# A hybrid attention and pooling layer: attention weights as the stationary operand, gates by token, tabulated instruction orders, loads in one queue

### What does this kernel compute?

```python
z = _rms(x, norm_w) @ w_in        # 1024 -> 2304: q 512 | k 128 | v 128 | g_a 512 | u 512 | g_p 512
q, k = _rms(q per head), _rms(k per head)          # 8 query heads, 2 key heads, of 64
s = q . k / 8, valid for 0 <= q_pos - k_pos <= 128  # blocks of 128 queries against 2 blocks of keys
p = softmax([s, sink])[..., :-1]
attn = p @ v
d = trailing mean of u over 2 / 4 / 8 / 16 positions, minus u
pool = (d @ w_pool per group) * pool_scale
y = x + concat(attn * silu(g_a), pool * silu(g_p)) @ w_out     # 1024 -> 1024
```

### What was edited?

1. The weighted sums: P (key by query, of one head) is the stationary operand, and V with a column of ones beside it is moved, so that a block's result is query by (head, 64 values and a denominator). The reciprocal is VectorE's, of 8 values a token. After the gate's multiplication a new step transposes the block on TensorE (`tr`) and VectorE copies it out (`te`).
2. The attention gates are projected by token: hT stationary, four weight groups moved (`ga`).
3. The order of each engine and the PSUM bank of each TensorE step are written out in tables. Blocks with keys in the same tile come ahead of a tile's first block; 15 matmuls on ones (`warm`) stand among the first transposes.
4. Halo rows, sample rows, the second tile's rows, the second constants and both weight matrices come by the GpSimd queue in one list.
5. Four buffers hold the residual rows; the sums are written in place and stored from there.

```diff
+LOADS = [('w', 2), ('c', 0), ('w', 0), ('x', 9), ('x', 4), ('w', 3), ('w', 1), ('w', 4), ('x', 5), ('w', 6), ('w', 5),
+         ('wp', 0), ('x', 6), ('x', 7), ('w', 7), ('x', 8), ('w', 8), ('wo', 0), ('wo', 1), ('wo', 2), ('wo', 3),
+         ('wo', 4), ('wo', 5), ('wo', 6), ('wo', 7)]
+ORDER = {
+    "PE": """
+        warm.0.6 xt.0@0 warm.1.5 xt.1@1 warm.3.5 xt.2@2 warm.5.4 xt.3@3 z1.0.5@0 z.0.5 z1.0.0@1 z.0.0 z1.0.1@2
...
+        out1.2.3.1@0 out.2.3.1 out1.3.0.0@2 sc.3.7 out.3.0.0 tr.3.2@3 pv.3.6 out1.3.0.1@1 out.3.0.1 pv.3.7
+        out1.3.1.0@0 out.3.1.0 out1.3.1.1@2 out.3.1.1 tr.3.3@3 out1.3.2.0@1 out.3.2.0 out1.3.2.1@0 out.3.2.1
+        out1.3.3.0@2 out.3.3.0 out1.3.3.1@3 out.3.3.1
...
+        Vall = sb("Vall", [128, TOK // 128 + 1, 2, 66], BF16)
...
+                if kind == "warm":
+                    pe.wait_ge(s_ones, 1)
+                    for _ in range(step[2]):
+                        h.matmul(BS[:, 0:512].rearrange("p (r c) -> p r c", r=4), onesb[:],
+                                 onesb[:].unsqueeze(1).to_broadcast([128, 4, 128]), start=True, stop=True)
...
+                    for k in range(4 * half, 4 * half + 4):
+                        ins = h.matmul(bank[:].rearrange("p (c d) -> p c d", c=4), hT[t % 2][:, k, b * 128:(b + 1) * 128],
+                                       win[:, GA0:GA0 + 4, k, :], start=(k == 0), stop=(k == 7))
...
-                    for hh in range(2):
-                        hp = slice(64 * hh, 64 * hh + 64)
-                        h.matmul(BDEN[hp, :], onesb[:, 0:64], pt[:, hh], start=(pc == 0), stop=(pc == 1),
-                                 tile_position=(0, 64 * hh))
-                    for hh in range(2):
-                        hp = slice(64 * hh, 64 * hh + 64)
-                        ins = h.matmul(BPV[hp, :], Vall[:, blk + pc, 64 * hh:64 * hh + 64], pt[:, hh],
-                                       start=(pc == 0), stop=(pc == 1), tile_position=(0, 64 * hh))
+                    for c in range(4):
+                        for hh in range(2):
+                            at = 512 * (c // 2) + 65 * (2 * (c % 2) + hh)
+                            ins = h.matmul(BO[:, at:at + 65], pt[:, hh, c * 128:(c + 1) * 128],
+                                           Vall[:, t * 4 + bi + pc, hh, 0:65], start=(pc == 0 and c % 2 == 0 and hh == 0),
+                                           stop=(pc == 1), skip_group_check=True)
+                elif kind == "tr":
+                    pe.wait_ge(s_mixa, nth[("eb", step[1], step[2])])
+                    bank_free(pe, step)
+                    for c in range(4):
+                        ins = h.transpose(half_bank(step)[:, c * 128:(c + 1) * 128], mixt[:, c * 128:(c + 1) * 128], identb)
+                    ins.then_inc(s_fill, 1)
...
-                elif kind == "el":
-                    i = nth[step]
-                    act.wait_ge(s_den, i)
-                    h.activation(out=rden[:], in_=rden[:], func=AF.Ln).then_inc(s_rlog, 1)
-                    act.wait_ge(s_rlog, i)
-                    h.activation(out=rden[:], in_=rden[:], func=AF.Exp, scale=-1.0).then_inc(s_rden, 1)
...
+                elif kind == "eb":
+                    h.tensor_tensor(out=rd, in0=heads[:, :, :, 64], in1=esink8[:].rearrange("p (n e) -> p n e", n=2),
+                                    op=ALU.add).then_inc(s_den, 1)
+                    dve.wait_ge(s_den, i)
+                    h.reciprocal(out=rd8[:], in_=rd8[:]).then_inc(s_rden, 1)
+                    dve.wait_ge(s_rden, i)
...
+                    h.tensor_tensor(out=og[:].rearrange("p (n e d) -> p n e d", n=2, e=4), in0=heads[:, :, :, 0:64],
+                                    in1=rd.unsqueeze(3).to_broadcast([128, 2, 4, 64]), op=ALU.mult).then_inc(s_oT, 1)
+                elif kind == "te":
+                    h.tensor_copy(out=mixT[step[1] % 2][:, 0:4, b * 128:(b + 1) * 128],
+                                  in_=half_bank(label)[:, 0:512].rearrange("p (c q) -> p c q", c=4)).then_inc(s_dve, 1)
...
                 elif kind == "eb":
...
+                    if i > 1:
+                        was = [st for st in orders["POOL"] if st[0] == "eb"][i - 2]
+                        pool.wait_ge(s_fill, C.filled[("tr", was[1], was[2])])
+                    h.tensor_tensor(out=mixt[:], in0=og[:], in1=sga[:, b, :], op=ALU.mult).then_inc(s_mixa, 1)
```

More of the change, by code:

```diff
@@ L91, in is_qk @@
 def is_qk(j):
     return j == K or Q0 <= j < GA0
[L95 to L164, removed]
@@ L188, in project @@
[L188 to L214, removed]
@@ L217, in output @@
[L217 to L234, removed]
@@ L237, in row_transpose @@
[L237 to L255, removed]
@@ L258, in weighted @@
[L258 to L265, removed]
-def attention_block(line, t, b, base):
-    first, every, second, lag = BLOCKS[t]
-    time = base + first + every * b
-    line.later(time, scores, t, 2 * b)
-    line.later(time + second, scores, t, 2 * b + 1)
-    line.later(time + lag, weighted, t, b)
@@ L304, in gates @@
-def gates(line, t):
-    if t == 1:
-        line.on("ACT", line.now + MISC["sgs"], "sgs")
-    for j in GATES:
-        project(line, t, j)
-        if t == 2 and j == GP0 + 1:
-            sample_merge(line)
-        if t == 2 and j == GA0 + 1:
-            sample_output(line)
-def attention(line, t):
-    nxt, prv, base = t + 1, t - 1, line.now
-    outs = [(prv, b, nh) for b in range(4) for nh in range(2)]
-    if nxt < NTILE:
-        line.on("POOL", max(base + 0.2, line.pool_free), "uh", nxt)
-    else:
-        outs += [(t, b, nh) for b in range(4) for nh in range(2)]
-    for b in range(4):
-        attention_block(line, t, b, base)
-        if t + 2 < NTILE:
-            rows_in(line, XFIRST[t + 2] + b, base + ROWS[3][0] + ROWS[3][1] * b)
-    if t == 1:
-        sample_in(line, base)
-    if t == 2:
-        line.on("SP", base + 1.0, "oldp")
-        for i in range(8):
-            line.on("SP", base + 2.0 + 4.0 * i, "old", i)
-    for j in BESIDE[t]:
-        if j is not None:
-            project(line, nxt, j)
-        else:
-            output(line, *outs.pop(0))
-    line.flush()
@@ L343, in small @@
-def small(line, kind, *rest):
-    line.take_bank(kind, *rest)
-    line.pe(TOOK["small"], kind, *rest)
-    line.on("DVE", line.now + 0.25, kind, *rest)
-    line.on("SP", line.now + 1.2, kind, *rest)
-    line.read_out(line.now + 1.1, kind, *rest)
-def sample_scores(line, hh):
-    line.take_bank("ssc", hh)
-    line.pe(0.5, "ssc", hh)
-    line.on("ACT", line.now + 0.25, "ssc", hh)
-    line.read_out(line.now + 0.9, "ssc", hh)
-    line.on("DVE", line.now + 1.0, "ssc", hh)
-def sample_merge(line):
-    line.take_bank("sden")
-    line.take_bank("sx")
-    line.pe(2.4, "spv")
-    line.on("DVE", line.now + 0.25, "sepi")
-    line.read_out(line.now + 1.5, "sden")
-    line.read_out(line.now + 1.5, "sx")
@@ L369, in sample_in @@
-def sample_in(line, base):
-    line.later(base + MISC["snk"], small, "snk")
-    line.later(base + MISC["snu"], small, "snu")
-    for a in range(2):
-        line.later(base + MISC["kt"] + 3 * a, small, "kt", a)
-        line.later(base + MISC["hist"] + 3 * a, small, "hist", a)
-    for g in range(4):
-        line.on("DVE", base + MISC["spl"] + 0.2 * g, "spl", g)
-        line.later(base + MISC["spp"] + g, pool_proj, SMP, g)
-    line.later(base + MISC["ssc"], sample_scores, 0)
-    line.later(base + MISC["ssc"] + 1, sample_scores, 1)
@@ L383, in make_order, with parse @@
-def make_order():
-    line = Line()
-    startup(line)
-    for t in range(1, NTILE):
-        if t == LAST:
-            line.on("SP", line.now + 1, "fin_kv")
-            line.later(line.now + 5, small, "fin_u")
-        gates(line, t)
-        attention(line, t)
-    return line
+def parse(text):
+    out, banks = [], {}
+    for word in text.split():
+        word, _, bank = word.partition("@")
+        kind, *rest = word.split(".")
+        step = (kind, *(int(x) if x.isdigit() else x for x in rest))
+        out.append(step)
+        if bank:
+            banks[step] = [int(x) for x in bank]
+    return out, banks
@@ new lines, with __init__ @@
+class Banks:
+    def __init__(self, banks, pe_order):
+        self.of, self.before = {}, {}
+        held = [None] * NBANK
+        for step in pe_order:
+            if step not in banks:
+                continue
+            kind = step[0]
+            if kind == "spv":
+                labels = [("sden",), ("sx",)]
+            else:
+                labels = [({"z1": "z", "out1": "out", "ga1": "ga"}.get(kind, kind), *step[1:])]
+            for label, i in zip(labels, banks[step]):
+                self.of[label], self.before[label], held[i] = i, held[i], label
@@ L419, in __init__ @@
         for st in orders["ACT"]:
-            if (st[0] == "z" and not is_qk(st[2])) or st[0] in ("ssc", "nrm"):
+            if (st[0] == "z" and not is_qk(st[2])) or st[0] in ("ssc", "nrm", "ga"):
                 self.by_act[st] = len(self.by_act) + 1
```

(179 more changed lines are left out.)

241 lines of the change are left out of this document (122 added, 119 removed).

### Where does the old version spend its time?

One profiled execution on the slowest core, in us unless ns is written; L12 is line 12 of the kernel. 1 busy time (PEld: TensorE's weight loads), 2 busy tenths in 40 slices (PEclk: granted clock), 3 DMA queues, 4 the chain that ended last, 5 costly groups with the idle time before them and its releaser, 6 DMA issues.

```text
span 280.5 us, 5092 instructions; the slowest of 8 cores (276.9 to 280.5 us)
## 1 busy us (share of the span) xinstructions
PE 254.2 (91%) x1639; PEld 119.7 (43%) x1639; DVE 157.7 (56%) x236; ACT 166.7 (59%) x282; POOL 84.0 (30%) x84
## 2 busy tenths in 40 slices
PE   4349859989896999999999999999999999999995
PEld 1245424543342484455355445443533444333342
DVE  1562463349558773427978984235557434178852
ACT  3435797979798855287768443335876633465410
POOL 0610000015788685000135581000235740004110
PEclk9999988999999999999999998899999999999999
DMA  6999999391003999600440113025513740045133
GB/s 155 283 171 210 223 216 156 131 289 42 0 0 40 145 238 242 163 0 11 141 154 5 65 49 124 2 70 227 192 70 117 244 150 6 1 162 214 75 152 150
DMA packets 11450, 35.66 MB, mean 127 GB/s; under 512 B 2000, under 2 KB 2672, under 8 KB 11281
## 3 DMA queue, kind: packets, MB, share of 16 engines
q1 hardware_dynamic: 7871, 27.04, 28.3%
q0 software_dynamic: 3264, 8.00, 18.2%
q10 hardware_dynamic: 290, 0.30, 0.6%
HBM read 34.66 MB, written 11.21 MB: 163 GB/s over the span
## 4 chain that ended last, share of the span: by engine, by line
PE 72%; DVE 7%; ACT 5%; issue 5%; DMA 4%; POOL 4%; SPq 0%; DVEq 0%; ACTq 0%; POOLq 0%
PE B L692 37%; PE B L770 16%; DMA xb<-xh 4%; PE B L687 3%; PE BS L724 3%; PE B L652 3%; PE BDEN L740 3%; POOL pta L1161 2%; PE BPV L744 2%; DVE hn L972 2%; POOL ptb L1161 1%; PE B L673 1%; PE B L702 1%; DVE dT L1014 1%; PE B L714 1%
## 5 line engine op out<-in xcount | busy, mean ns | idle before, releaser
L692 PE MATMUL B<-hT,win 128*128 128x512 bf16 x544 | 129.2, 385 | 0.9 <-DVE hT L979 0.5
L692 PEld LDWEIGHTS B<-hT,win 128*128 128x128 bf16 x544 | 52.0, 99 | 63.3 <-issue 8.8
L770 PE MATMUL B<-wout,mixT 128*128 128x512 bf16 x256 | 60.5, 380 | 0.0
L1172 POOL TENSOR_TENSOR mixT<-rden,sga 128x512 bf16<-128x512 f32 x16 | 22.3, 1396 | 105.2 <-DVE rden L1055 105.2
L1041 DVE TENSOR_TENSOR PT<-PT,cstf 128x1024 bf16<-128x1024 bf16 x32 | 26.9, 841 | 24.1 <-ACT PT L936 24.1
L936 ACT ACTIVATE PT<-BS 128x1024 bf16<-128x1024 f32 x32 | 32.7, 1021 | 10.9 <-PE BPV L744 8.7
L1161 POOL TENSOR_TENSOR pta<-uT 128x527 f32<-128x527 f32 x16 | 18.6, 1164 | 67.0 <-ACT uT L899 46.8
L770 PEld LDWEIGHTS B<-wout,mixT 128*128 128x128 bf16 x256 | 23.7, 98 | 29.7 <-issue 4.4
L972 DVE SCALAR_TENSOR_TENSOR hn<-xb,st,nwb_s 128x1024 bf16<-128x1024 f32 x16 | 21.4, 1338 | 9.6 <-ACT st L871 8.6
L652 PE MATMUL B<-cstf,hn 128*128 128x128 bf16 (+1 forms) x144 | 12.6, 240 | 9.9 <-DVE hn L972 9.7
L1074 DVE TENSOR_TENSOR ysb<-B,xr 128x512 f32<-128x512 f32 x24 | 16.4, 685 | 9.1 <-PE B L770 8.7
(11 more groups left out here) (123 smaller groups left out, 285.7 us busy)
## 6 DMA issues: line engine op xcount, KB each, us to landing
xb<-xh SPq DMA_DIRECT2D x16, 512.0 KB, 9.5
y<-ysb SPq DMA_DIRECT2D x15, 512.0 KB, 2.9
xr<-xh SPq DMA_DIRECT2D x12, 512.0 KB, 4.4
win<-w_in POOLq DMA_DIRECT2D x9, 512.0 KB, 24.2
wout<-w_out POOLq DMA_DIRECT2D x8, 256.0 KB, 11.2
nks<-ck SPq DMA_DIRECT2D x3, 256.0 KB, 4.8
nvs<-cv SPq DMA_DIRECT2D x3, 256.0 KB, 4.8
ysb<-xh SPq DMA_DIRECT2D x1, 512.0 KB, 12.7
```

Source lines behind the costliest of these rows:

```text
L692: ins = h.matmul(bank[:, 0:T], win[:, j, k, :], H[:, k, 0:T], start=(k == 0), stop=(k == 7))
L770: ins = h.matmul(bank[:], mixT[src % 2][:, m, b * 128:(b + 1) * 128], wout[:, m, nh * 512:(nh + 1) * 512], start=(m == 0), stop=(m == 7))
L1172: h.tensor_tensor(out=mixT[t % 2][:, 0:4, b * 128:(b + 1) * 128], in0=rden[:].rearrange("p (c q) -> p c q", c=4), in1=sga[:, :, b * 128:(b ...
```

### How long did it take before?

| | |
|---|---|
| time, median of 3 runs | 282.89 us (282.79 to 300.69) |
| profiled execution, span of its slowest core | 280.5 us (its cores 276.9 to 280.5) |
| TensorE busy | 254.2 us, 91% |
| VectorE, ScalarE, GpSimd busy | 157.7, 166.7, 84.0 us |
| mean granted TensorE clock, cores | 0.988 to 0.994 |
| DMA queues in the first 60 us | weights (q0) 4.85 MB written, 51.0% of 16 engines; rows (q1) 6.87 MB, 35.9% |

### What did the forecast say?

TensorE was taken to bound the kernel, busy 254.2 of 280.5 us; 2 us less work, 2 us less early idling and 4 us less later idling sum to 8 us, near 275 us, 267.5 to 282 in 8 of 10 cases.

### Did it help?

The kernel now needs 1.2% more time.

The changed kernel takes 286.38 us (285.16 to 287.63), the kernel before 283.51 us on the same chips. The ratio is 1.0118, interval 1.0071 to 1.0165: slower by about 1.2%, where 275 us was forecast. The ratio is taken from fast executions alone, and the 283.51 us is a median over four executions of the kernel before, one of which ran in a slower state (300.69 us); the median of the other three is 282.89 us.

The account below looks back on a forecast made before the run.

Parts of the forecast that it names:

- loads in order of use and the new orders can fill these holes: 4 us: TensorE's idling at 30 to 40 us (3 us) and 75 to 100 us (3.3 us), with neighbours: 4 us less.
- take away nothing that TensorE is seen to wait for: Buffers for residual rows: claimed to remove no wait seen on TensorE, with no time counted for them.
- The strongest risk I named: Path from weighted sum to output, misjudged by 1 us in each of 16 blocks: about 289 us; slower given 0.09.
- the forecast 8 us: Whole kernel: 2 us less TensorE work, 2 us less from 10 to 20 us, 4 us of later idling filled.
- The work of the weighted sums: TensorE's weighted sums: 14.1 us before, 6 to 11.5 after plus 3.6 for transposes; net 0 to 4 us less, say 2.
- The warming matmuls: First projection, 10 to 20 us: should save 1.6 us lost to half speed after idling; 2 us given for this stretch.
- Logarithm and exponential off ScalarE: ScalarE: 16 of 624 ns each twice leave it, 20 us in all, helping fill TensorE's later idle stretches.

### Why was the prediction wrong?

The forecast was 275 us, faster by 2.8%: less TensorE work for 2 us, warming matmuls and earlier dense work for 2 us, and 4 us of idling filled by new orders and by loads in order of use. The kernel took 286.4 us, 1.012 of the kernel before: slower by 1.2%.

The main cause is the order of the loads in SyncE's queue. The change put four residual loads (2 MB), and a load that waits for the sample rows, ahead of the third tile's rows; the kernel before had issued those rows first. The first row block landed 20.8 us after its issue, ScalarE, which works in order, stood before it, and TensorE waited 10.2 us in one piece for the exponential behind it. With the third tile's four row loads put ahead of both and nothing else changed, the kernel took 277.8 us in one comparison and 275.1 us in another (0.981 and 0.974 of the kernel before). The Trainium skill, in "PSUM — Partial Sum Buffer", section "Engine vs sequencer instructions", calls ScalarE's queue a strict FIFO; the trace agrees, with the exponential at 80.86 us behind a row step that had stood 11.5 us.

**The step that failed** is "loads in order of use and the new orders can fill these holes: 4 us". I took the words for the fact. The list in the GpSimd queue is in order of use; SyncE's order, which was in the diff too, is not: its first two entries are the residuals and then one row block, and the next entry waits for the sample rows. The residuals were first read at 87.8 us, while ScalarE came to the row block at 67.6 us. The sum had no term for what a load issued later costs. The residual buffers, of which the forecast said that they "take away nothing that TensorE is seen to wait for", were put at nothing; but filling four of them (2 MB) ahead of the rows, where the kernel before filled two behind them, is what made the rows late.

The strongest risk I named was another: 1 us in each of 16 blocks on the longer way from weighted sum to output. Its time, 289 us (16 us on 275 make 291), came near the measured one by a mechanism that did not act: the transposes of the attention blocks waited 1.1 us for GpSimd in all.

With the loads in order the holes were filled nearly as forecast. With the row loads first and without the warming matmuls the profiled span was 274.1 us against 280.5 in the kernel before. TensorE's idling went from 280.5 - 254.2 = 26.3 us to 274.1 - 251.4 = 22.7 us, 3.6 us less, and its busy time from 254.2 to 251.4 us, 2.8 us less. (Over the cores whose matmul records are all there, the idling is 24.8 to 26.3 us in the kernel before and 20.7 to 24.7 us in this one.) Together that is 6.4 of the forecast 8 us. So the 4 us hung on an order of loads that the changed kernel did not have.

**The clock after the wait** was not in the sum. After the 10.2 us of idling TensorE ran some 4.5 us at 1.2 GHz (four matmuls of 512 columns in 1.71 instead of 0.86 us), 2.2 us more.

**The work of the weighted sums** was right in kind and undersized. A block took 1.01 us for its eight half-array matmuls (0.34 + 0.22 + 0.22 + 0.23); it now takes twice 0.25 us for sixteen of 65 columns, 31 ns each with their stationary operands, and 0.22 us for the transposes. Over 16 blocks that is 16.2 against 11.5 us, 4.6 us less, at best: 0.25 and 0.22 are the shortest pieces in the chain of the changed kernel, which also has 0.35 us for eight of them and up to 0.40 us for transposes. Counting what each of these matmuls adds to TensorE's busy time in the two traces, it is 16.45 against 12.91 us, 3.5 us less. The forecast was "0 to 4 us less, say 2"; its own figures (14.1 us before, 6 to 11.5 and 3.6 after) go from 1.0 us more to 4.5 us less. The half clock in the first 128-column matmuls of the V projection is gone as well (136 of them 10.4 us before, 8.6 after).

**The warming matmuls** (20, not 15: 6 + 5 + 5 + 4) were given 1.6 us. They do raise the clock, but in the slowest core's trace the time is waited away at once, for the second weight group; without them the kernel with rows first took 275.7 us against 275.1 with them, no difference by the intervals. Without them the first eight 512-column matmuls took 3.57 us instead of 1.89, at half clock, and the wait behind them 0.57 us instead of 2.30.

**Logarithm and exponential off ScalarE** were to free 20 us there. ScalarE is busier instead, 175.9 us against 166.7: the new order changes between Silu and the exponential more often, with 35 loads of a function table, 1.28 us each, where there were 15, 25.7 us more. What this costs the kernel as a whole no run here shows.

**How the 20.8 us of that load divide.** In the trace of the changed kernel the four residuals landed at 64.0, 67.9, 71.2 and 75.1 us and the row block behind them at 79.0. With the four row blocks first, the first of them landed at 64.0 us; with this one alone first, it landed at 63.7 us, 8.9 us after its issue. So the place behind four residuals made up some 15 of the 20.8 us. That four loads cost so much hangs on the other queue: residuals and row block landed 3.3 to 3.9 us apart while the GpSimd queue moved output weights (until 75.5 us) and key cache (until 80.2 us), and the next row blocks, at 83.1, 84.4 and 85.7 us, 1.3 us apart. An estimate from these: with the GpSimd queue idle, the four residuals would have delayed the row block by some 5 us instead of 15.

The Trainium skill, in "DMA: Bandwidth & Descriptors", section "Issuing engines are not separate DMA queues", says that loads of all issuing engines run on the same 16 DMA engines and interleave. The trace of the changed kernel agrees: from 20 to 55 us the GpSimd queue alone took 103% of the 16 engines, and from 60 to 75 us, with both queues at work, it took 58.4% and SyncE's 46.9%.

Open: what the output weights alone do to the wait, as no run moved them. With the key cache's load moved later TensorE's wait was 8.1 us and the kernel took 285.1 us, one run.

### What carries over to other kernels?

Where two queues that work in order meet (one that issues loads, one that consumes them), compare for every load its place in the issuing queue with the time of its first use, and look at what the entries ahead of it wait for; one wrong place in such an order cost more than the whole change gained. A late load is best mended where it is issued: moving its consumer, the row steps of two blocks, took away 4 us where moving the loads took away 8.6, since the order of TensorE holds the same block at a place of its own. And a wait that goes is only a gain if the next wait on the path does not take it over, as with the warming matmuls and with one row block moved alone.

### What did the runs show of the hardware?

- Matmuls of 65 columns, each with its own stationary operand of 128x128, ran at 31 ns (eight in 0.25 us); those of 16 columns took 24 ns, those of 128 columns 56 ns.
- A row block of 512 KB took 20.8 us from issue to landing when issued behind 2 MB in its queue and beside the output weights in the other, and 8.9 us with the other queue as busy and nothing ahead of it in its own; the shortest in the trace of the changed kernel took 4.0 us.
- In the changed kernel the GpSimd queue alone held the 16 DMA engines full (103% from 20 to 55 us); with SyncE's queue beside it, it had 58.4% and the other 46.9% (60 to 75 us). Loads of 512 KB in SyncE's queue landed 3.3 to 3.9 us apart beside the GpSimd queue's and 1.3 us apart after they had ended.
- After 10.2 us without work TensorE took 1.71 us for four matmuls of 512 columns, and, from 87.65 us on, 1.73 us for eight.
- ScalarE's reciprocal had taken two activations of 128x512 (0.62 and 0.63 us in the mean); VectorE's of 8 values a token takes 0.20 us, with 0.16 us for the sink term.
